# Prompt scores as three fp32r products of split q and k in a two-layer attention decoder

## The diff under test

q and k are split into a rounded part and a rest, and each fp32 score product becomes three fp32r products. Two steps are added to the list: `k_split` once per layer and `q_split` once per pair. ScalarE writes the rounded part into tiles of `z` that are free at that time; VectorE writes the rest over q and k in `h`. TensorE waits for both before the scores of a pair.

```diff
--- before.py
+++ after.py
@@ -67,6 +67,7 @@
 ROPED = [KS, KS + 1, KW, KW + 1] + list(range(Q, Q + 8))
 
 RING = 5
+K_HI, Q_HI = 2, 6
 
 PRM = {}
 _at = 0
@@ -104,8 +105,8 @@
         if n == 18:
             order.append(("v_new", 0))
     order += [("cmp_k", 0), ("gates", 0), ("cmp_v", 0), ("cmp_sum", 0), ("cmp_sum", 1), ("dense", 21),
-              ("cmp_rope", 0), ("cmp_vrows", 0), ("dense", 22), ("cmp_scores", 0), ("dense", 23), ("cmp_soft", 0),
-              ("dense", 24)]
+              ("cmp_rope", 0), ("cmp_vrows", 0), ("dense", 22), ("cmp_scores", 0), ("k_split", 0), ("dense", 23), ("cmp_soft", 0),
+              ("q_split", 0), ("dense", 24)]
     nxt = 25
     for p in range(PAIRS):
         order.append(("scores", p))
@@ -120,6 +121,8 @@
                 order.append(("scale", u - 1))
             order.append(("dense", nxt))
             nxt += 1
+            if g2 == 0 and p + 1 < PAIRS:
+                order.append(("q_split", p + 1))
             if g2 and p > 0:
                 order.append(("pv", p - 1))
             if g2:
@@ -271,7 +274,9 @@
 
         x_hi = sb("x_hi", [P, KT8, T], F32R)
         x_lo = sb("x_lo", [P, KT8, T], F32R)
+        z_at = nc.sbuf_base
         z = sb("z", [P, KT8, T])
+        z_r = shared("z_rounded", [P, KT8, T], z_at)
         m_at = nc.sbuf_base
         m = sb("m", [P, KT8, T])
         m_lo = shared("m_lo", [P, KT8, T], m_at)
@@ -393,6 +398,8 @@
         cmp_shifted, cmp_exped, cmp_probs = sem("cmp_shifted"), sem("cmp_exped"), sem("cmp_probs")
         max_ready, probs_ready = sem("max_ready"), sem("probs_ready")
         early_odd = sem("early_odd_scores")
+        k_hi_ready, k_split = sem("k_hi_ready"), sem("k_split")
+        q_hi_ready, q_split = sem("q_hi_ready"), sem("q_split")
         q_pad_clear, q_pad_ready = sem("q_pad_clear"), sem("q_pad_ready")
         k_new_ready = sem("k_new_ready")
         one_max_ready, one_exped, one_probs = sem("one_max_ready"), sem("one_exped"), sem("one_probs")
@@ -743,30 +750,42 @@
                         late = [out_bank(step, i, g2) for g2 in range(2)]
                         early = out_bank(step, i, 2)
 
-                        def late_scores(g2, br):
-                            rows = slice(g2 * HD, g2 * HD + HD)
-                            pe.matmul(late[g2][:, br * 2 * P:(br + 1) * 2 * P], h[rows, tile, P:2 * P],
-                                      h[rows, (KS, KW)[br] + gp, 0:2 * P], start=(br == 0), stop=False,
+                        def factors(rows, part):
+
+                            q_high, k_high = z_r[rows, Q_HI + i % 2, :], z_r[rows, K_HI:K_HI + 4, :]
+                            q_rest, k_rest = h_r[rows, tile, :], h_r[rows, KS:KS + 4, :]
+                            return ((q_high, k_high), (q_rest, k_high), (q_high, k_rest))[part]
+
+                        def late_scores(g2, br, part):
+                            q_of, k_of = factors(slice(g2 * HD, g2 * HD + HD), part)
+                            pe.matmul(late[g2][:, br * 2 * P:(br + 1) * 2 * P], q_of[:, P:2 * P],
+                                      k_of[:, 2 * br + gp, 0:2 * P], start=(br == 0 and part == 0), stop=False,
                                       skip_group_check=True)
 
-                        def early_scores(g2):
-                            rows = slice(g2 * HD, g2 * HD + HD)
+                        def early_scores(g2, part):
+                            q_of, k_of = factors(slice(g2 * HD, g2 * HD + HD), part)
                             return pe.matmul(early[:, g2 * 2 * P:(g2 + 1) * 2 * P].rearrange("p (a n) -> p a n", a=2),
-                                             h[rows, tile, 0:P], h[rows, KS + gp:KW + gp + 1:KW - KS, 0:P],
-                                             start=(g2 == 1), stop=False, skip_group_check=True)
+                                             q_of[:, 0:P], k_of[:, gp:gp + 3:2, 0:P],
+                                             start=(g2 == 1 and part == 0), stop=False, skip_group_check=True)
 
                         def masked(bank_, parts, j):
                             done(pe.matmul(parts, ident_b[:, :],
                                            causal_b[:, :].unsqueeze(1).to_broadcast([P, parts.shape[1], P]),
                                            start=False, stop=True, skip_group_check=True), step, i, j)
 
-                        early_scores(1).then_inc(early_odd, 1)
-                        late_scores(0, 0)
-                        late_scores(1, 0)
-                        late_scores(0, 1)
-                        late_scores(1, 1)
+                        pe.wait_ge(k_split, l + 1)
+                        pe.wait_ge(q_split, l * PAIRS + i + 1)
+                        for part in range(3):
+                            ins = early_scores(1, part)
+                            late_scores(0, 0, part)
+                        ins.then_inc(early_odd, 1)
+                        for part in range(3):
+                            late_scores(1, 0, part)
+                            late_scores(0, 1, part)
                         pe.wait_ge(early_odd, l * PAIRS + i + 1)
-                        early_scores(0)
+                        for part in range(3):
+                            late_scores(1, 1, part)
+                            early_scores(0, part)
                         for g2 in range(2):
                             masked(late[g2], late[g2][:, :].rearrange("p (a n) -> p a n", a=2)[:, :, P:2 * P], g2)
                         masked(early, early[:, :].rearrange("p (a n) -> p a n", a=4), 2)
@@ -995,6 +1014,17 @@
                         emptied_by(ins, step, i, 0)
                         emptied_by(act.activation(halves[:, which, NB:NB + 2, :, :].rearrange(
                             "p s g c -> p (s g c)"), bank[FILL[step, i, 1][0]][:, 0:CMP_OWN // KT8], ACT.Copy), step, i, 1)
+                    elif step == "k_split":
+                        act.wait_ge(roped, (l + 1) * len(ROPED))
+                        act.activation(z_r[:, K_HI:K_HI + 4, 0:SEQ], h[:, KS:KS + 4, 0:SEQ], ACT.Copy
+                                       ).then_inc(k_hi_ready, 1)
+                    elif step == "q_split":
+                        if i < 2:
+                            wait_filled(act, l, "cmp_scores", 0)
+                        else:
+                            wait_filled(act, l, "scores", i - 2, 2)
+                        act.activation(z_r[:, Q_HI + i % 2, 0:SEQ], h[:, Q + i, 0:SEQ], ACT.Copy
+                                       ).then_inc(q_hi_ready, 1)
                     elif step == "cmp_soft":
                         act.wait_ge(cmp_shifted, l + 1)
                         act.activation(cs[:, :, :], cs[:, :, :], ACT.Exp).then_inc(cmp_exped, 1)
@@ -1268,6 +1298,15 @@
                         dve.tensor_tensor(cs[:, :, :], cs[:, :, :], c_max[:, :].unsqueeze(2).to_broadcast([P, 32, CT]),
                                           ALU.subtract).then_inc(cmp_shifted, 1)
                         dve.wait_ge(cmp_shifted, l + 1)
+                    elif step == "k_split":
+                        dve.wait_ge(kv_stored, (l + 1) * 16)
+                        dve.wait_ge(k_hi_ready, l + 1)
+                        dve.tensor_tensor(h_r[:, KS:KS + 4, 0:SEQ], h[:, KS:KS + 4, 0:SEQ],
+                                          z_r[:, K_HI:K_HI + 4, 0:SEQ].bitcast(F32), ALU.subtract).then_inc(k_split, 1)
+                    elif step == "q_split":
+                        dve.wait_ge(q_hi_ready, l * PAIRS + i + 1)
+                        dve.tensor_tensor(h_r[:, Q + i, 0:SEQ], h[:, Q + i, 0:SEQ],
+                                          z_r[:, Q_HI + i % 2, 0:SEQ].bitcast(F32), ALU.subtract).then_inc(q_split, 1)
                     elif step == "cmp_soft":
                         dve.wait_ge(cmp_exped, l + 1)
                         link(dve.tensor_reduce(c_sum[:, :], cs[:, :, :], AX_X, ALU.add))
```

## The computation

```python
q = partial_rope(q, qpos)
ks_new = partial_rope(ks_new, qpos)
kw_new = partial_rope(kw_new, qpos)
...
s_s = jnp.einsum('bqgrh,bgqkh->bqgrk', qg, ks) * scale
p_s = masked_softmax(s_s, m_s[:, :, :, None, :])
...
s_w = jnp.einsum('bqgrh,bkgh->bqgrk', qg, kw) * scale
p_w = masked_softmax(s_w, m_w[None, :, None, None, :])
```

## Where the time went without the edit

| what | value |
|---|---|
| time, median of 3 runs | 821.28 us (820.14 to 822.15) |
| profiled execution: its own time, its span | 820.7 us, 819.1 us |
| TensorE matmul busy | 791.7 us (97%) |
| VectorE busy | 557.6 us (68%) |
| ScalarE busy | 392.7 us (48%) |
| VectorE busy in 118 to 210 us (pairs of layer 1) | 77.67 of 92 us |
| TensorE waits in 118 to 210 us, in all | 0.9 us |
| one rest of a weight on VectorE (128x1024) | 1231 ns |
| chain that ended last | TensorE 92%, VectorE 3%, ScalarE 3% |

### Profiler output for the unedited kernel

How to read it: one execution, slowest core, us unless ns; L and a number is a source line. 1 busy time by engine, 2 the same in 40 slices (tenths; PEclk the granted TensorE clock), 3 DMA queues, 4 the chain that set the end, 5 groups by cost and what they waited for, 6 DMA issues and landing times.

```text
span 819.1 us, 16906 instructions
## 1 busy us (share of the span) xinstructions
PE 791.7 (97%) x6364; PEld 731.9 (89%) x6364; DVE 557.6 (68%) x1044; ACT 392.7 (48%) x773; POOL 90.5 (11%) x165
## 2 busy tenths in 40 slices
PE   6999999999999999999789999999999999999994
PEld 6999598888889999999699987989888999999993
DVE  4676278887769675656567753698876886665664
ACT  4443236666365544443353422566655564444333
POOL 2330243000100000000023204410000000000000
PEclk9999999999999999999999999999999999999998
DMA  7877367542754655554357845665339456555531
GB/s 271 287 245 253 107 204 265 202 124 84 235 213 155 180 181 181 180 180 155 128 186 246 289 134 155 201 239 204 90 96 332 121 178 182 180 182 182 180 101 53
DMA packets 39482, 150.72 MB, mean 184 GB/s; under 512 B 5744, under 2 KB 5744, under 8 KB 38768
## 3 DMA queue, kind: packets, MB, share of 16 engines
q1 hardware_dynamic: 31104, 111.33, 42.0%
q0 software_dynamic: 8304, 38.37, 14.0%
HBM read 144.73 MB, written 13.34 MB: 193 GB/s over the span
## 4 chain that ended last, share of the span: by engine, by line
PE 92%; DVE 3%; ACT 3%; issue 1%; DMA 1%; SPq 0%; DVEq 0%; ACTq 0%
PE bank L594 22%; PE bank L595 22%; PE bank L596 22%; PE bank L678 3%; PE bank L798 3%; PE bank L628 1%; PE bank L642 1%; PE bank L748 1%; PE bank L605 1%; PE bank L754 1%; PE bank L839 1%; PE bank L919 1%; PE bank L680 1%; PE bank L778 1%; PE bank L728 1%
## 5 line engine op out<-in xcount | busy, mean ns | idle before, releaser
L594 PE MATMUL bank<-x_hi,w_hi 128*128 128x264 f32 x1200 | 351.6, 293 | 0.0
L596 PE MATMUL bank<-x_lo,w_hi 128*128 128x264 f32 x1200 | 341.1, 284 | 0.0
L595 PE MATMUL bank<-x_hi,w_lo 128*128 128x264 f32 x1200 | 340.8, 284 | 0.0
L1093 DVE TENSOR_TENSOR w_lo<-ring,w_hi 128x1024 fp32r<-128x1024 f32 x202 | 248.6, 1231 | 131.4 <-ACT w_hi L935 127.4
L935 ACT ACTIVATE w_hi<-ring 128x1024 fp32r<-128x1024 f32 x202 | 213.0, 1055 | 61.2 <-PE bank L596 34.3
L594 PEld LDWEIGHTS bank<-x_hi,w_hi 128*128 128x128 f32 x1200 | 226.8, 189 | 5.9 <-issue 4.9
L595 PEld LDWEIGHTS bank<-x_hi,w_lo 128*128 128x128 f32 x1200 | 227.0, 189 | 0.8
L596 PEld LDWEIGHTS bank<-x_lo,w_hi 128*128 128x128 f32 x1200 | 226.1, 188 | 0.0
L594 PE MATMUL bank<-h_rounded,w_hi 128*128 128x264 f32 x352 | 102.2, 290 | 0.0
L595 PE MATMUL bank<-h_rounded,w_lo 128*128 128x264 f32 x352 | 100.2, 285 | 0.0
L983 ACT ACTIVATE h<-bank 128x264 f32<-128x264 f32 x88 | 34.6, 393 | 121.2 <-PE bank L596 113.1
(11 more groups left out here) (239 smaller groups left out, 1002.6 us busy)
## 6 DMA issues: line engine op xcount, KB each, us to landing
ring<-weights_dram SPq DMA_DIRECT2D x206, 512.0 KB, 3.7
cache_a<-kcmp_dram POOLq DMA_DIRECT2D x32, 128.0 KB, 3.9
cache_b<-vcmp_dram POOLq DMA_DIRECT2D x32, 128.0 KB, 3.5
cache_a<-ksel_dram POOLq DMA_DIRECT2D x32, 128.0 KB, 2.7
cache_b<-vsel_dram POOLq DMA_DIRECT2D x32, 128.0 KB, 3.3
cache_a<-kwin_dram POOLq DMA_DIRECT2D x2, 2048.0 KB, 12.4
cache_b<-vwin_dram POOLq DMA_DIRECT2D x2, 2048.0 KB, 9.1
kv_dram<-h POOLq DMA_DIRECT2D x2, 1584.0 KB, 8.5
```

The source lines that it names most:

```text
L594: pe.matmul(out, w_high[:, k0 + k, :], high, start=(k == 0), stop=False)
L595: pe.matmul(out, w_rest[:, k0 + k, :], high, start=False, stop=False)
L596: ins = pe.matmul(out, w_high[:, k0 + k, :], rest, start=False, stop=(k == kn - 1))
L1093: dve.tensor_tensor(w_lo[:, slot % RING], ring[:, slot % RING], w_hi[:, d % HI_RING].bitcast(F32), ALU.subtract).then_inc(w_lo_ready, 1)
```

## Measured

Run time went up by 0.51%.

| what | before | after |
|---|---|---|
| time, median of 6 runs each | 821.74 us | 825.62 us |
| ratio, with its 95% interval | | 1.0051 (1.0038 to 1.0064) |
| profiled execution: its own time, its span | 820.7 us, 819.1 us | 826.57 us, 824.9 us |
| mean granted TensorE clock of it | 0.993 | 0.984 |

The kernel became slower by about half a per cent, some 4 us.

What follows compares the result with a forecast made beforehand. TensorE was taken as the limit where the prompt's scores are made. Faster products save 3.1 us, the first steps' waits cost 3.8, other splits nothing: +0.7 us, 822.0 us, range 818.0 to 835.0.

Steps and rivals of the forecast that it cites:

- a rival that did not come true: Score steps: fp32r products of the two halves do not overlap, eighteen take 2.16 us, 837 us; no chance of its own given.
- Eighteen fp32r products on alternating row halves run as nine overlapped pairs, 1.28 us per step instead of 1.50.: Score steps on TensorE: a saving of 0.22 us each, 3.1 us over fourteen steps, all but the first of each layer.
- 0.2 us of filling: Score step on TensorE: time added to the 1.08 us of nine pairs, giving 1.28 us.
- The first scores of each layer must wait for the compressed softmax, and this costs 1.9 us per layer, 3.8 in all.: First score step: waits for VectorE's rest of q of pair 0; scores begin near 523.6, the turning product near 525.3.
- The other splits fit into idle time.: Splits other than the first q split: fit into idle time of ScalarE and VectorE, adding nothing to the sum.

## Afterwards

### Why the range held and the size was off

The kernel became 3.9 us slower (821.74 to 825.62 us, ratio 1.0051, interval 1.0038 to 1.0064). The main cause is one wait per layer: the first scores wait 2.35 us for the rest of q, which VectorE makes only behind its whole softmax of the compressed scores. With nothing changed but that this one split was made earlier, the wait and the low clock behind it were gone and the time fell to 818.34 us, 0.32% under the kernel before. The opposite test agrees: the kernel before, with its fp32 products and no splits, rose to 827.41 us in the median of five when its first scores had to wait for that softmax.

The forecast was 822.0 us, no measurable change, in a range of 818 to 835. The change was clear of noise and lay 3.6 us above that figure. That the range held owes something to luck: its room above 822 was there for a rival that did not come true, not for the cost that did. The steps of the forecast:

- *Eighteen fp32r products on alternating row halves run as nine overlapped pairs, 1.28 us per step instead of 1.50.* Right: 1.27 us in the trace. The way from the third to the eighth scores, which holds five score steps, took 54.2 us instead of 55.3 us, 0.23 us less for each. The rival, that the halves would not overlap and the time would be 837 us, fell with this (its price of 2.16 us per step left out the 0.2 us of filling that the main sum has). The Trainium skill, page "TensorE: Matmul & The Clock Gate", section "Part 3: Packing small matmuls — row/col tiling", states that products placed on different tiles of the array run concurrently; the trace agrees also for fp32r at 64 rows, with the two products of a pair at most 0.04 us apart at the full clock.
- *The first scores of each layer must wait for the compressed softmax, and this costs 1.9 us per layer, 3.8 in all.* The wait was found in the right place, but this is the term that was mis-sized. The wait alone came out near the estimate. The forecast had the scores begin 2.1 us later, of which the shorter score step gives back 0.2 us. The trace shows a wait of 2.35 us: the softmax ended 1.8 us behind the dense step, as forecast, but the rest of a q tile took 0.42 us and not 0.33, and the first product came 0.15 us behind it. At the full clock, with the wait filled with useless products, the net loss is 2.1 to 2.2 us per layer, 4.3 in all. What was missing is the clock. In both layers of the profile TensorE's granted clock was 0.5 for some 3 us behind the idle stretch, and pairs of products then followed after 0.22 us instead of 0.12. First to second scores took 9.6 us, against 8.1 us when the same wait was filled and the clock stayed at 1.00: 1.5 us per layer, 3 us in all.
- *The other splits fit into idle time.* Not quite. With the splits added alone and nobody using them, the kernel took 823.50 us against 821.26 (ratio 1.0024). In its trace 1.3 us of this lie between the first and the third scores; about half is a longer wait of the transposition of the probabilities for VectorE, the other half a gap on TensorE whose cause the profile does not name. The later pairs lose nothing. In the changed kernel itself the gap is missing and what is left is about 0.2 us per layer (second to third scores take 12.2 us as before, with products 0.2 us shorter), 0.4 in all.

With these sizes the sum is -3.2 for the faster products (14 steps of 0.23 us), 4.3 for the wait, 3.0 for the clock and 0.4 for the load: 4.5 us for a measured 3.9. It need not come closer, because the low clock behind an idle stretch of this length does not come each time: in one execution with a wait of 1.9 us alone it came in layer 2 and not in layer 1. How much of the total is the clock's is shown better by the traces than by the times: with the wait filled the time fell from 825.62 to 823.90 us, 1.7 us and not 3, and the intervals of the two ratios (1.0051 and 1.0036) overlap. With the split made early, some of VectorE's load is left: its trace shows about 0.55 us per layer between the second and third scores, and its time is 2.9 us, its profiled span 2.1 us below that of the kernel before.

### What to carry to other kernels

When a change gives an engine that is never idle a new operand, look at when the first one of a sequence is ready, not at the steady state: the later pairs had their split in the middle of the pair before, and one instruction queued behind a chain of other work on VectorE turned a gain of 3 us (818.34 us with the split early) into a loss of 4. The place of a step in an engine's list is as much part of a change as the instruction. And an idle stretch of about 2 us on TensorE should be priced at more than its own length (here 2.35 us, and 1.5 us on top) where the granted clock may be at half behind it.

### What the runs showed of the hardware that was not expected

The clock also fell where TensorE was not idle by its records. Behind the compressed scores (32 records of products of 32 columns, 3.7 us by the trace) the kernel before was at 0.5 in layer 2 and at 1.00 in layer 1, with the same instructions; the way from there to the first scores then took 11.0 us instead of 9.5. Its stretches in layer 1 and in layer 2 (the columns are stretch, busy us and instructions of TensorE, its weight loads, VectorE, ScalarE and GpSimd, granted clock, share of the DMA engines, GB/s):

```profile
112.00:114.00 2.00, 2.00 (x18) 2.00 (x18) 1.50 (x3) 0.00 (x0) 0.78 (x2) 1.00 0.47 145
...
514.00:516.00 2.00, 2.00 (x10) 2.00 (x10) 1.70 (x4) 0.00 (x0) 1.32 (x2) 0.50 0.41 125
```

In layer 2 all six profiles of this case have it, in layer 1 only that of the kernel after, so the latter had it in both layers. In layer 1 nothing of the change precedes it on TensorE, so this 1.5 us in its span is not counted to the change here.

The two falls may hang together. TensorE stood idle ahead of the first scores in four layers that a trace shows (two of the kernel after, two of the kernel with the wait alone). In three of them the clock fell behind the idle stretch, and in the same three it had fallen behind the compressed scores about 10 us earlier; in the fourth it did neither. No run here separates the two.
